# Splitting the 128 tokens of a core into two chunks of 64, eight chunks apart, and gathering the first chunk's expert rows while the second half of the recurrence is computed

## The chip, the cores and the metric

The kernel runs on the 8 cores of one Trainium2 chip. Every core runs the same program on its own data, and there is no traffic between the cores. The metric is the device time in microseconds of the slowest core.

## What is computed

The block takes 1024 tokens of width 1024 (float32). Cut to what matters here:

```python
h = rmsnorm(x)                                   # per token
q, z, i, gate, swq, swkv = split(h @ w_in)       # 512 + 512 + 512 + 512 + 512 + 256 columns
# recurrence, 4 heads of 128, S is 128 x 128 per head, strictly causal over all tokens
f = lb + (1 - lb) * sigmoid(z);  k = 1 - f
S_t = diag(f_t) S_(t-1) + k_t v_t^T;  o_t = S_t^T silu(q)_t
# windowed attention: 8 heads of 64, a token sees its own chunk of 64 and the chunk before
x = x + concat(norm(o) * silu(gate), windowed) @ w_out
# retrieval: per token 8 heads, each picks 16 rows of a table of 16384 by two sets of 128 keys
e = top16 by (top16(q1 . keys1) + top16(q2 . keys2));  g = softmax(scores)
x = x + sum over the 128 rows e of  g * gelu(u[e] . h2) * v[e]          # h2 = rmsnorm(x)
out = rmsnorm(x)
```

A row of the table (`peer_uv`, u and v side by side) is 8 KB, and each of a core's 128 tokens needs 128 rows: 134 MB per core are gathered from DRAM.

## The kernel before

A core owns 128 tokens that follow one another. Since the recurrence runs over all tokens before them and the cores don't speak to each other, each core computes keys, forget factors and values of the seven blocks of 128 tokens ahead of its own again (for the first cores they are zeros), sums them into one state of four 128x128 matrices, and then does its own block: recurrence inside the block, attention, output projection. That is `mixer()`, lines 112 to 918. Only then comes `experts()`, lines 920 to 1284, with the queries, the selection and the gathers. Each engine has its own stream of instructions, written out in order; semaphores join them.

In the mixer a product of 512 columns is made as three products of rounded halves (line 728), so weights and tokens are first split into a high and a low part by ScalarE (lines 545, 553, 559), VectorE (321, 327) and GpSimd (272 to 284). Per block VectorE caps the forget projection (line 335), ScalarE takes Exp, Ln and Exp of it (line 565 is the last), VectorE makes keys and forget factors in five passes of 128x512 (line 344 among them), TensorE sums the logarithms from the block's end, ScalarE takes an Exp, and TensorE adds keys times values to the state.

In the expert stage one **slot** is one of the 128 rows of every token. GpSimd issues the gather of a slot, 128 rows of 8 KB or 1.05 MB, into a ring of 12 buffers that reuses the memory of the weights (line 991). VectorE takes 128 dot products with the u half (line 1145), ScalarE takes Gelu for four slots at a time (1209), multiplies by the gate (1214) and makes a diagonal matrix (1221), and TensorE adds diagonal times the v half into two banks (1279), which frees the buffer. Between the dots VectorE selects the next head's rows (`choose`, lines 1026 to 1124). The very first gather, of slot 0, needs only the best row of head 0 (`lead_row`, line 1073).

```python
976  def gather(s):                                                  # GpSimd
...      if s >= RING: pool.wait_ge(S["vd"], s - RING + 1)
991      pool.indirect_dma_start(rings[s % RING], None, a["peer_uv"], ...)
1145 v.scalar_tensor_tensor(junk[:, slot % 2], u[slot % RING], 1.0, h2[:], ALU.mult, ALU.mult,
...                          accum_out=dots[:, slot:slot + 1]).then_inc(S["dot"], 1)
1209 s.step(f(acts[:, at], dots[:, at], ACT.Gelu))                  # four slots
1279 done = mm(bank(B_Y + half), diag[:, slot % DIAGS], vr[slot % RING][:, HALVES[half]], ...)
```

Of the kernel before, what the change touches and what calls it, by code (L numbers as in the profile page):

```python
# [8 lines left out]
F32R = mybir.dt.float32r  # L9
# [9 lines left out]
PRE = NCORES - 1  # L19
HG = 4  # L20
HW = HG * P
SW_HEADS, SW_KV, HD, CHUNK = 8, 2, 64, 64
GROUP = SW_HEADS // SW_KV
KV = 2 * SW_KV * HD
WIN = 2 * CHUNK
LEVELS = 7
PH, NKEYS, TOPK = 8, 128, 16
NHK = PH * TOPK
EPS = 1e-6
# [3 lines left out]
NEG = -3.0e38  # L33


# [3 lines left out]

NORMED = [PRE, 0, 1, PRE - 1] + list(range(2, PRE - 1))  # L40
OWN = 0

BATCHES = [slice(0, 1), slice(1, 3), slice(3, 5), slice(5, 1 + PRE)]


def norm_column(j):
    return NORMED.index(j)


def batch_of(column):  # L50
    return next(n for n, cols in enumerate(BATCHES) if column < cols.stop)


def shape_constants():
# [5 lines left out]
    level = np.zeros((P, LEVELS + 1, P), np.float32)  # L60
    for n in range(LEVELS):
        w = P >> (n + 1)
        same = (t[:, None] // (2 * w)) == (t[None, :] // (2 * w))
        level[:, n] = same & ((t[:, None] // w) % 2 == 0) & ((t[None, :] // w) % 2 == 1)
    level[:, LEVELS] = ident
    slopes = 2.0 ** (-8.0 * (np.arange(1, SW_HEADS + 1, dtype=np.float32) / SW_HEADS))
    alibi = np.zeros((P, SW_HEADS, WIN), np.float32)
    q = np.arange(CHUNK)[:, None]
    j = np.arange(WIN)[None, :]
    own_first = np.where(j < CHUNK, np.abs(q - j), q + WIN - j)  # L70
    in_order = np.abs(q + CHUNK - j)
    for h in range(SW_HEADS):
        alibi[:CHUNK, h] = -slopes[h] * own_first
        alibi[CHUNK:, h] = -slopes[h] * in_order
    first = alibi.copy()
    first[:CHUNK, :, CHUNK:] = -1e30
    iota = np.tile(np.arange(TOPK, dtype=np.float32), (P, 1))
    shared = {"c_ident": ident, "c_upto": upto, "c_later": later, "c_level": level, "c_iota": iota}
    return shared, first, alibi
# [24 lines left out]
def inverse_root(nc, s, r, x, tmp):  # L104

    s.step(nc.vector.tensor_tensor(tmp, r, r, ALU.mult))
    s.step(nc.vector.tensor_tensor(tmp, tmp, x, ALU.mult))
# [4 lines left out]
def mixer(nc, a, ident, xown, mixT, wa, wa_lo, wb, wb_lo, quarters, wout, ps, hand):  # L112

    with ExitStack() as right, ExitStack() as ctx:
        def sb(name, shape, dt=F32):
            return ctx.enter_context(nc.sbuf_tensor("m_" + name, shape, dt))

        def far(name, shape, dt=F32R):
            return right.enter_context(nc.sbuf_tensor("m_" + name, shape, dt, side="right"))

        def sem(name):
            return ctx.enter_context(nc.semaphore("m_" + name))

        wa_hi = far("wa_hi", [P, 2, DC, HW])
        wb_hi = far("wb_hi", [P, DC, HW])
        xo_hi, xo_lo = far("xo_hi", [P, DC, P]), far("xo_lo", [P, DC, P])
        window = far("window", [P, 2, SW_HEADS, P], F32)
        xhi, xlo = far("xhi", [P, 2, DC, P]), far("xlo", [P, 2, DC, P])

        g1c = sb("g1c", [P, DC])  # L130
        later, upto, ones = sb("later", [P, P]), sb("upto", [P, P]), sb("ones", [P, 1])
        tiny, unit, undo = sb("tiny", [P, 1]), sb("unit", [P, 1]), sb("undo", [P, 1])
        sink, esink = sb("sink", [P, SW_HEADS]), sb("esink", [P, SW_HEADS])
        lb2 = sb("lb2", [P, 2, HW])
        hgn = sb("hgn", [P, HW])
        stat = sb("stat", [P, 4, 1 + PRE])
        xg = sb("xg", [P, DC, P])
        xst = sb("xst", [P, D])
        xraw = sb("xraw", [P, DC, P])
        qg = sb("qg", [P, 2, HW])  # L140
        vown = sb("vown", [P, HW])
        swq = sb("swq", [P, GROUP, SW_KV, HD])
        swkv = sb("swkv", [P, 2, SW_KV * HD])
        ez, rz, ff, kk, vp, kd = (sb(n, [P, HW]) for n in ("ez", "rz", "ff", "kk", "vp", "kd"))
        btot = sb("btot", [P, HG])
        qT, kT = sb("qT", [P, HG, P]), sb("kT", [P, HG, P])
        bT, eb = sb("bT", [P, HG, P]), sb("eb", [P, HG, P])
        attn_o = sb("attn_o", [P, 2, HG, P])
        state = sb("state", [P, HG, P])
        ssum = sb("ssum", [P, 2, SW_HEADS])  # L150
        ostat = sb("ostat", [P, 3, HG])


        xprev = mixT[:, 0:HG].rearrange("p c t -> p (c t)").rearrange("p (c t) -> p c t", c=DC)
        qb = mixT[:, 0:HG]
        r_silu = attn_o[:, 1].rearrange("p h t -> p (h t)")
        e_silus = [place.rearrange("p h t -> p (h t)") for place in (attn_o[:, 0], mixT[:, HG:])]
        attn, oS = attn_o[:, 0], attn_o[:, 1]
        alibi, st = window[:, 0], window[:, 1]
        pT = alibi  # L160
        swqT, swkT = st[:, 0:GROUP], st[:, GROUP:GROUP + 2]


        stream = [wb[:, n * DC * HW:(n + 1) * DC * HW].rearrange("p (c n) -> p c n", c=DC) for n in range(2)]
        stream_lo = [wb_lo[:, n * DC * HW:(n + 1) * DC * HW].rearrange("p (c n) -> p c n", c=DC) for n in range(2)]
        HALF_OF = {"swq": 0, "q": 1, "swkv": 0, "gate": 1}
        taken = [0]

        def scratch(*shape):
            n = int(np.prod(shape))  # L170
            v = wb[:, taken[0]:taken[0] + n]
            taken[0] += n
            assert taken[0] <= DC * HW
            return v.rearrange("p (a b) -> p a b", a=shape[0])

        level = scratch(LEVELS + 1, P)
        pick = scratch(LEVELS + 1, P)
        dec, ke = scratch(LEVELS, P), scratch(LEVELS, P)
        kvmix = scratch(2, SW_KV * HD)

        def bank(n, k=1, heads=None):
            v = ps[:, n:n + k, :].rearrange("p a b -> p (a b)")
            return v if heads is None else v.rearrange("p (h t) -> p h t", h=heads)

        B_Z, B_I, B_PART, B_BTOT, B_SUF, B_KDV = 0, 1, 2, 3, 4, 5
        B_ZOWN = 3
        B_VOWN, B_CUM, B_KT, B_QT, B_SWQT, B_SWKT = 5, 2, 3, 2, 2, 6
        B_SW = (6, 7)
        B_SQ, B_PT, B_OT, B_LEVELS, B_O, B_ONT, B_OUT = 6, 6, 2, 6, 2, 3, 6

        names = "g1_in xg_in prev_in xown_in tables_in lb_in z0_in z1_in i0_in i1_in swq_in q_in swkv_in gate_in alibi_in level_in xst_in xraw_in"
        L = {n: sem(n) for n in names.split()}
# [9 lines left out]
        def _(sp):  # L202
            def columns_input(j):

                if j > 0:
                    sp.wait_ge(S["xlo"], j)
# [1161 lines left out]
```

## Time and profile before

| | us |
|---|---|
| runs shown, median of 3 | 631.84 (631.69 to 634.56) |
| the profiled execution, its own time | 630.99 |
| its span on the slowest cores (2 and 7) | 629.2 |
| spans of the eight cores | 621.1 to 629.2 |
| first gather issued on core 2 | 210.27 |

The views are of core 2. A row of a timeline or of the chain is start and length in us, engine, line, operation, result <- operands by the program's names, shape and count; in brackets stands the idle time before and what ended it. A row of the windows gives busy time of each engine in a stretch, with TensorE's granted clock (1.00 is 2.4 GHz, 0.50 is 1.2 GHz), the mean busy share of the 16 DMA engines and the rate they moved. Names that begin with m_ are the mixer's, with e_ the expert stage's.

### The profile page before, as it was taken

What the parts mean: (1) busy time and instruction counts of PE and PEld (TensorE: products, weight loads), DVE (VectorE), ACT (ScalarE), POOL (GpSimd) and SP (SyncE); (2) the same over time, 40 slices, a digit from 0 to 9 for tenths busy, and PEclk for the clock granted to TensorE, in tenths of its full rate; (3) what the DMA queues carried; (4) which work ended last, traced back from release to release, by engine and by line L of the source; (5) the groups of instructions that cost most, each with busy time, mean ns of one, the idle gap of its engine ahead of it and who ended that gap; (6) DMA issues with size and microseconds to landing.
All of it is one profiled execution on the core that took longest, in us unless ns stands there. A gap on an engine that the chain in (4) does not pass through costs nothing.

```text
span 629.2 us, 5078 instructions; the slowest of 8 cores (621.1 to 629.2 us)
## 1 busy us (share of the span) xinstructions
PE 486.6 (77%) x1624; PEld 284.6 (45%) x1624; DVE 387.4 (62%) x816; ACT 194.2 (31%) x473; POOL 200.4 (32%) x150
## 2 busy tenths in 40 slices
PE   0899989698999725996798597768578588756874
PEld 0688777587865602453345244325234233322331
DVE  4987588987963784383663665556457339434344
ACT  3638736133421213113311513311421323112113
POOL 1333560821000352442242153334143253433300
PEclk9899999888999857787687699779788897988788
DMA  8776434000997499999999999999999999999980
GB/s 262 234 242 227 151 101 167 1 33 2 299 328 276 145 312 333 349 340 347 334 324 338 343 345 338 336 332 342 341 344 347 324 337 336 346 341 344 324 335 33
DMA packets 26122, 171.99 MB, mean 273 GB/s; under 512 B 3312, under 2 KB 4720, under 8 KB 8048
## 3 DMA queue, kind: packets, MB, share of 16 engines
q0 software_dynamic: 18432, 134.23, 62.4%
q1 hardware_dynamic: 7664, 37.44, 18.1%
q8 instruction: 13, 0.21, 0.1%
q14 instruction: 13, 0.11, 0.1%
HBM read 171.13 MB, written 0.52 MB: 273 GB/s over the span
## 4 chain that ended last, share of the span: by engine, by line
PE 32%; DMA 25%; ACT 5%; issue 4%; DVE 2%; POOL 1%; DVEq 0%; POOLq 0%; ACTq 0%
PE ps L1279 26%; DMA wout<-peer_uv,e_rows 15%; DMA vring<-peer_uv,e_rows 10%; PE ps L1241 4%; ACT e_wts L1214 2%; PE ps L1256 1%; ACT e_diag L1221 1%; DVE e_junk L1145 1%; ACT L1191 1%; ACT e_acts L1209 1%; POOL uring L991 0%; PE ps L1249 0%; POOL wout L991 0%; ACT e_ss L1186 0%; ACT e_junk L1171 0%
## 5 line engine op out<-in xcount | busy, mean ns | idle before, releaser
L1279 PE MATMUL ps<-wb,e_diag 128*128 128x512 f32 x168 | 94.8, 719 | 48.0 <-ACT e_diag L1221 48.0
L1279 PE MATMUL ps<-wout,e_diag 128*128 128x512 f32 x160 | 90.4, 722 | 27.6 <-ACT e_diag L1221 27.6
L1279 PEld LDWEIGHTS ps<-wb,e_diag 128*128 128x128 f32 x168 | 37.9, 231 | 100.7 <-ACT e_diag L1221 53.6
L1279 PE MATMUL ps<-uring,e_diag 128*128 128x512 f32 x88 | 56.1, 796 | 29.3 <-ACT e_diag L1221 29.3
L1145 DVE SCALAR_TENSOR_TENSOR e_junk<-wb,e_h 128x1024 f32<-128x1024 f32 x42 | 51.1, 1225 | 42.7 <-DMA wb<-peer_uv,e_rows 42.0
L1145 DVE SCALAR_TENSOR_TENSOR e_junk<-wout,e_h 128x1024 f32<-128x1024 f32 x42 | 51.0, 1224 | 39.0 <-DMA wout<-peer_uv,e_rows 38.8
L991 POOL DMA_INDIRECT wb<-peer_uv,e_rows x41 | 44.5, 1085 | 84.1 <-PE ps L1279 78.1
L1279 PEld LDWEIGHTS ps<-wout,e_diag 128*128 128x128 f32 x160 | 36.4, 232 | 77.0 <-issue 45.1
L991 POOL DMA_INDIRECT wout<-peer_uv,e_rows x42 | 46.0, 1095 | 74.4 <-PE ps L1279 71.7
L1209 ACT ACTIVATE e_acts<-e_dots 128x4 f32<-128x4 f32 x32 | 6.6, 207 | 183.6 <-DVE e_junk L1145 183.6
L1279 PEld LDWEIGHTS ps<-uring,e_diag 128*128 128x128 f32 x88 | 21.7, 256 | 60.2 <-ACT e_diag L1221 33.7
L991 POOL DMA_INDIRECT uring<-peer_uv,e_rows x22 | 26.8, 1219 | 64.7 <-PE ps L1279 63.8
L728 PE MATMUL ps<-m_wa_hi,m_xhi 128*128 128x512 f32 x112 | 45.4, 406 | 0.1
L728 PE MATMUL ps<-m_wa_hi,m_xlo 128*128 128x512 f32 x112 | 44.3, 395 | 0.0
L728 PE MATMUL ps<-wa_lo,m_xhi 128*128 128x512 f32 x112 | 44.2, 395 | 0.0
L1279 PE MATMUL ps<-vring,e_diag 128*128 128x512 f32 x88 | 42.7, 631 | 0.0
L1221 ACT ACTIVATE e_diag<-ident,e_wts 128x128 f32<-128x128 f32 x126 | 40.3, 390 | 1.1
L1145 DVE SCALAR_TENSOR_TENSOR e_junk<-vring,e_h 128x1024 f32<-128x1024 f32 x22 | 26.8, 1227 | 20.3 <-DMA vring<-peer_uv,e_rows 19.5
L1145 DVE SCALAR_TENSOR_TENSOR e_junk<-uring,e_h 128x1024 f32<-128x1024 f32 x22 | 26.8, 1224 | 20.1 <-DMA uring<-peer_uv,e_rows 19.7
L1122 DVE TENSOR_REDUCE e_zsum<-e_gates 128x1 f32<-128x16 f32 x8 | 1.4, 169 | 53.8 <-ACT e_gates L1191 53.8
L272 POOL TENSOR_TENSOR m_xraw<-m_xraw,m_g1c 128x1024 f32<-128x1024 f32 x7 | 17.4, 2481 | 45.5 <-DMA m_xraw<-xT 45.5
L991 POOL DMA_INDIRECT vring<-peer_uv,e_rows x22 | 25.0, 1135 | 16.1 <-PE ps L1279 15.0
(250 smaller groups left out, 805.5 us busy)
## 6 DMA issues: line engine op xcount, KB each, us to landing
wout<-w_out SPq DMA_DIRECT2D x1, 4096.0 KB, 16.7
wa<-w_query SPq DMA_DIRECT2D x2, 2048.0 KB, 13.8
m_xraw<-xT SPq DMA_DIRECT2D x7, 512.0 KB, 10.0
m_xst<-x SPq DMA_DIRECT2D x7, 512.0 KB, 4.3
wa<-w_z SPq DMA_DIRECT2D x2, 1024.0 KB, 10.9
wa<-w_i SPq DMA_DIRECT2D x2, 1024.0 KB, 16.8
wb<-w_swq SPq DMA_DIRECT2D x1, 2048.0 KB, 12.9
wb<-w_q SPq DMA_DIRECT2D x1, 2048.0 KB, 16.3
```

Of the source, the lines that this page charges most:

```text
L272: nc.gpsimd.tensor_tensor(xraw[:], xraw[:], g1c[:].unsqueeze(2).broadcast_to([P, DC, P]), ALU.mult).then_inc(S["xs"], 1)
L728: done = mm(out, xv[:, c, :], wv[:, c, :], start=(c == 0 and m == 0), stop=(c == DC - 1 and m == 2))
L991: pool.indirect_dma_start(rings[s % RING], None, a["peer_uv"], bass.IndirectOffsetOnAxis(ap=at, axis=0)).then_inc(uv_in[s % RING], 16)
L1122: s.step(v.reduce_sum(zsum[:, 0:1], gates[:, h, :], AX_X))
L1145: v.scalar_tensor_tensor(junk[:, slot % 2], u[slot % RING], 1.0, h2[:], ALU.mult, ALU.mult, accum_out=dots[:, slot:slot + 1]).then_inc(S[" ...
L1191: f(gates[:, h, :], gates[:, h, :], ACT.Exp).then_inc(S["gx"], 1)
L1209: s.step(f(acts[:, at], dots[:, at], ACT.Gelu))
L1214: done = s.mark(f(wts[:, slot:slot + 1], gates[:, h, k:k + 1], ACT.Copy, scale=acts[:, slot:slot + 1]))
L1221: f(diag[:, slot % DIAGS], ident[:], ACT.Copy, scale=wts[:, slot:slot + 1]).then_inc(S["diag"], 1)
L1241: done = mm(bank(B_Q + h % 2)[:, n * P:(n + 1) * P], w[:, c, at:at + P], hT[:, c, :], start=(c == 0), stop=(c == DC - 1))
L1256: done = mm(bank(B_Y + half), mixT[:, c, :], wout[:, c, HALVES[half]], start=False, stop=(c == HG - 1))
L1279: done = mm(bank(B_Y + half), diag[:, slot % DIAGS], vr[slot % RING][:, HALVES[half]], start=(slot == 0), stop=(slot == ON_PE - 1))
```

## The change

`mixer()` and `experts()` become one `build()`, rewritten throughout. What it does:

- **Tokens.** A core owns two chunks of 64 tokens, eight chunks apart. The padded sequence of a core is eight blocks of 128, and the own chunks are the second halves of blocks 3 and 7. The blocks are taken in the order 3, 2, 1, 0, then 7, 6, 5, 4; the first four give the state ahead of the first chunk, and the next four are added to the state after it.
- **Products** are plain float32 products (lines 1106, 1119, 1202); the split into halves and its passes are gone. Work on the own tokens has 64 instead of 128 columns or rows: queries beside gate (1202), the levels within the chunk (level decays 874, weights 462), the output projection (1327).
- **Slots.** There are 64 slots for each chunk, still 128 in all and 1.05 MB each: a slot holds one row of each of 64 tokens for two heads (a **unit** is such a pair of heads, four units a chunk). The dot is made in place (line 624), Gelu for one slot at a time (929), the diagonal is 128x64 (935), and the two products of a slot go to the two halves of a bank (1392). The ring has 5 buffers instead of 12, and lies where the query, gate and window weights lay.
- **Order.** The first chunk's mixer, selection and first gather come before the second half of the recurrence. The instructions of blocks 4 to 7 are written between slots 0 and 55 on TensorE, ScalarE and VectorE. The selection of a unit, 16 steps, is done in four pieces behind slots 7 to 10 of each 16. Query weights and keys of later units, token blocks and the table of the window's biases are loaded while gathers run (SP's list, line 230 and after).
- **Functions of ScalarE.** A set of functions with Exp and Ln in it is loaded by hand at the start, and again after slot 127. In between each change to Exp, Ln or Gelu loads a table of its own: 60 loads in the whole program, 36 of them between slots 8 and 39; before there were 17 in all.

The diff, cut to what the steps of the prediction use:

```diff
-LEVELS = 7
+LEVELS = 6
+RING = 5
+DIAGS = 8
+ORDER = [3, 2, 1, 0, 7, 6, 5, 4]
...
-        RING, DIAGS, SET = 12, 8, 4
...
-            three_products(out, (xo_hi, xo_lo), (wa_hi[:, k], wa_lo[:, k]), (S["wa_lo"], 2 * k)).then_inc(S[done_sem], 1)
+                for c in range(lo, hi):
+                    done = mm(bank(B_Z), x2[:, XBUF[n], c, :], wzi[:, 0, c, :], start=(c == 0), stop=(c == DC - 1))
...
+                for c in range(DC):
+                    mm(bank(B_PART[g])[0:T], own[:, c, :], w_q[:, c, :], start=(c == 0), stop=(c == DC - 1))
+                    done = mm(bank(B_PART[g])[OWN], own[:, c, :], w_gate[:, c, :], start=(c == 0), stop=(c == DC - 1))
...
+                if s >= RING:
+                    pool.wait_ge(S["vd"], s - RING + 1)
+                elif s == 0:
+                    pool.wait_ge(S["part"], 2)
+                elif s == 2:
+                    pool.wait_ge(S["swkv"], 2)
...
+            def slot(n):                                   # VectorE
+                dve.wait_ge(uv_in[n % RING], 16 * (n // RING) + 16)
+                v.scalar_tensor_tensor(u[n % RING], u[n % RING], 1.0, h2[g], ALU.mult, ALU.mult,
+                                       accum_out=dots[:, n:n + 1]).then_inc(S["dot"], 1)
+                if k < PH and k != UNITS and 7 <= at < 11:
+                    for step in range(4 * (at - 7), 4 * (at - 7) + 4):
+                        choose(k, step)
...
+            slots(0, 7)
+            window_scores(1)
+            slot(7)
+            cap(4)
+            slots(8, 12)
+            keys_and_forget(4)
+            window_probs(1)
...
+            slots(36, 40)
+            decayed_keys(7)
+            add_to_later(7)
...
+            def exps(n):                                   # ScalarE
+                act.wait_ge(S["cap"], n + 1)
+                s.step(f(ez[:], ez[:], ACT.Exp))
+                s.step(f(rz[:], ez[:], ACT.Ln, bias=unit[:], scale=LN_SCALE))
+                f(rz[:], rz[:], ACT.Exp, bias=undo[:], scale=-1.0).then_inc(S["ex"], 1)
+            def slot(n):
+                act.wait_ge(S["dot"], n + 1)
+                s.step(f(dots[:, n:n + 1], dots[:, n:n + 1], ACT.Gelu))
+                s.step(f(wts[:, n % DIAGS:n % DIAGS + 1], gates[:, k, at:at + 1], ACT.Copy, scale=dots[:, n:n + 1]))
+                if n >= DIAGS:
+                    act.wait_ge(S["vd"], n - DIAGS + 1)
+                f(diag[:, n % DIAGS], pair[:, 0:T], ACT.Copy, scale=wts[:, n % DIAGS:n % DIAGS + 1]).then_inc(S["diag"], 1)
...
+            def slot(n):                                   # TensorE
+                for half in range(2):
+                    done = mm(bank(B_ACC[g])[half * T:(half + 1) * T], diag[:, n % DIAGS], vr[n % RING][:, half * HW:(half + 1) * HW],
+                              start=(m == 0), stop=(m == NHK // 2 - 1))
+                done.then_inc(S["vd"], 1)
```

On ScalarE, the expert stage had before (a gate's Exp with its table, then four slots at once with the Gelu table):

```order
L1186 ACTIVATE e_ss<-ps,e_stat 128x256
L1191 ACT_TABLE_LOAD
L1191 ACTIVATE e_gates<-e_gates 128x16
L1209 ACT_TABLE_LOAD
L1209 ACTIVATE e_acts<-e_dots 128x4
L1214 ACTIVATE e_wts<-e_gates,e_acts 128x1 x4
L1221 ACTIVATE e_diag<-ident,e_wts 128x128 x4
```

Now, at the place where block 4's forget projection is taken between slots 7 and 8 (`ez` and `rz` are the two buffers of that step), it has:

```order
L929 ACTIVATE dots<-dots 128x1
L932 ACTIVATE wts<-gates,dots 128x1
L935 ACTIVATE diag<-pair,wts 128x64
L791 ACT_TABLE_LOAD
L791 ACTIVATE ez<-ez 128x512
L792 ACT_TABLE_LOAD
L792 ACTIVATE rz<-ez,unit 128x512
L793 ACT_TABLE_LOAD
L793 ACTIVATE rz<-rz,undo 128x512
L929 ACT_TABLE_LOAD
L929 ACTIVATE dots<-dots 128x1
L932 ACTIVATE wts<-gates,dots 128x1
L935 ACTIVATE diag<-pair,wts 128x64
```

Each slot now has its own Gelu, and a pass of the recurrence stands between two slots with a table ahead of every function.

On VectorE, the expert stage had between two dots a piece of the selection of the next head alone:

```order
L1145 SCALAR_TENSOR_TENSOR e_junk,e_dots<-wb,e_h 128x1024
L1039 MAX_INDEX e_i<-e_v,e_rest 128x8 x2
L1103 CAST e_i12f<-e_i 128x32
L1104 TENSOR_TENSOR e_cand<-e_v 128x256
L1026 MAX e_best<-e_cand 128x8
L1145 SCALAR_TENSOR_TENSOR e_junk,e_dots<-vring,e_h 128x1024
L1031 MAX_INDEX e_besti<-e_best,e_cand 128x8
L1032 MATCH_REPLACE e_rest<-e_best,e_cand 128x256
```

Now, around slots 14 to 20, it has the recurrence's passes there (`kk` and `ff` are keys and forget factors of block 5, `pick` and `attn` the weights inside the own chunk):

```order
L624 SCALAR_TENSOR_TENSOR pool,dots<-pool,h 128x1024 x2
L462 TENSOR_TENSOR pick<-ps,level 64x448
L463 TENSOR_REDUCE attn<-pick 64x64
L395 SCALAR_TENSOR_TENSOR ff<-ez,rz 128x512
L396 SCALAR_TENSOR_TENSOR kk<-ff,rz 128x512
L397 TENSOR_TENSOR kk<-kk,lb 128x512
L398 TENSOR_TENSOR ff<-ez,kk 128x512
L399 TENSOR_TENSOR ff<-ff,lb 128x512
L624 SCALAR_TENSOR_TENSOR pool,dots<-pool,h 128x1024 x3
L454 TENSOR_TENSOR qb<-qT,dec 128x64
L455 TENSOR_TENSOR pick<-dec,kT 128x384
L456 TENSOR_TENSOR dec<-dec,qT 128x384
```

The five passes of a block's keys, which stood ahead of all gathers, now stand between two slots' dots, behind ScalarE's three functions of the same block.

## Rows read from the trace of the kernel before

**Rows 1.** The page of core 2: engines; DMA queues (packets, MB, share)
```profile
PE 474.9 (75%) x1624; PEld 278.6 (44%) x1624; DVE 387.5 (62%) x816; ACT 194.0 (31%) x473; POOL 203.6 (32%) x150
q0 software_dynamic: 18432, 134.23, 62.5%
q1 hardware_dynamic: 7664, 37.44, 18.3%
```

**Rows 2.** Windows of core 2, columns in the first line; the last: line 1145 alone
```profile
core 2: us, PE busy (x) PEld busy (x) DVE busy (x) ACT busy (x) POOL busy (x), PEclk, DMA share, GB/s
0.00:20.00 20.00, 3.66 (x9) 3.00 (x10) 10.65 (x10) 7.17 (x5) 5.33 (x6) 1.00 0.85 279
120.00:140.00 20.00, 17.58 (x78) 14.49 (x79) 16.79 (x29) 6.70 (x10) 6.16 (x3) 0.83 0.07 26
216.00:616.00 400.00, 286.47 (x680) 131.75 (x680) 219.09 (x536) 97.85 (x314) 145.30 (x127) 0.84 0.98 333
230.00:610.00 380.00, 280.73 (x668) 129.57 (x669) 203.49 (x484) 96.09 (x311) 134.04 (x118) 0.84 0.99 338
...
216.00:616.00 400.00, 155.74 (x255) 0.84 0.98 333
```

**Rows 3.** Chain of waits, core 2: start us, us, what; around first gathers, and end
```profile
209.83 0.15 DVE e_lead_row L1073
...
588.60 26.62 DMA wout<-peer_uv,e_rows
615.25 1.25 DVE e_junk L1145 x2
618.18 2.86 PE ps L1279 x6
```

**Rows 4.** Timeline, GpSimd and DVE: start us, us; and the issues' time to landing
```profile
184.91 1.12 DVE L370 SCALAR_TENSOR_TENSOR m_state<-m_state,m_btot,ps 128x128 f32<-128x128 f32 x4 [1.25 <-PE ps L770]
...
210.27 1.11 POOL L991 DMA_INDIRECT wb<-peer_uv,e_lead_row  x1 [63.80 <-DVE e_lead_row L1073]
...
wb<-peer_uv,e_lead_row POOLq DMA_INDIRECT x1, 5.6
```

**Rows 5.** Timeline of TensorE at full granted clock: start us, us
```profile
65.20 0.39 PE L728 MATMUL ps<-wa_lo,m_xhi 128*128 128x512 f32 x1
65.44 0.39 PE L728 MATMUL ps<-m_wa_hi,m_xlo 128*128 128x512 f32 x1
...
88.24 1.59 PE L817 MATMUL ps<-m_window 64*64 64x128 f32 x32 [1.35 <-ACT m_window L664]
...
192.91 7.11 PE L1256 MATMUL ps<-wout,mixT 128*128 128x512 f32 x16 [0.30 <-PEq L114]
202.53 3.81 PE L1241 MATMUL ps<-e_hT,wb 128*128 128x128 f32 x32 [1.08 <-DVE e_hT L1133]
...
484.34 3.70 PE L1279 MATMUL ps<-wout,e_diag 128*128 128x512 f32 x8 [1.88 <-ACT e_diag L1221]
487.88 3.60 PE L1279 MATMUL ps<-wb,e_diag 128*128 128x512 f32 x8
```

**Rows 6.** VectorE, line 344: duration ns min/median/max, first and last start
```profile
L344 DVE TENSOR_TENSOR m_kk<-m_kk,m_lb x8: 691/693/4949, 40.5 to 174.3; 128x512 f32<-128x512 f32 x8
```

**Rows 7.** ScalarE by shape: busy us, mean ns | idle before
```profile
L1221 ACT ACTIVATE e_diag<-ident,e_wts 128x128 f32<-128x128 f32 x126 | 40.3, 390 | 1.1
L1214 ACT ACTIVATE e_wts<-e_gates,e_acts 128x1 f32<-128x1 f32 x128 | 27.2, 283 | 1.0
L565 ACT ACTIVATE m_rz<-m_ez,m_unit 128x512 f32<-128x512 f32 x8 | 5.8, 724 | 0.3
```

**Rows 8.** Timeline of ScalarE at a gate, in the gather stage
```profile
492.51 1.28 ACT L1191 ACT_TABLE_LOAD   x1
493.80 0.21 ACT L1191 ACTIVATE e_gates<-e_gates 128x16 f32<-128x16 f32 x1
494.03 1.28 ACT L1209 ACT_TABLE_LOAD   x1
```

More of the change, by code:

```diff
@@ L8 @@
 F32 = mybir.dt.float32
-F32R = mybir.dt.float32r
 U32 = mybir.dt.uint32
@@ L65, in shape_constants @@
[L65 to L74, printed above, removed]
+        w = T >> (n + 1)
@@ new lines, in _ @@
+            slot(21)
+            decayed_keys(5)
+            add_to_later(5)
+            slot(22)
+            weights(1, 1)
+            slot(23)
+            cap(6)
+            slot(24)
+            scale_x(7)
+            slots(25, 28)
+            decayed(1, 2)
+            keys_and_forget(6)
+            slots(28, 30)
+            weights(1, 2)
+            slots(30, 32)
+            decayed_keys(6)
+            add_to_later(6)
+            decayed(1, 3)
+            slot(32)
+            weights(1, 3)
@@ new lines, in _ @@
+            slot(33)
+            cap(7)
+            slots(34, 36)
+            keys_and_forget(7)
+            slots(36, 40)
+            decayed_keys(7)
+            add_to_later(7)
+            slots(40, 43)
+            dve.wait_ge(S["stp"], BLOCKS)
+            dve.wait_ge(S["bt_sb"], 2)
+            for h in range(HG):
+                done = v.scalar_tensor_tensor(state[:, h, :], state[:, h, :], btot[:, h:h + 1],
+                                              bank(B_KDV, 1, HG)[:, h, :], ALU.mult, ALU.add)
@@ new lines, in _ @@
+            done.then_inc(S["state"], 1)
+            slots(43, 46)
+            outputs(1)
+            slots(46, 48)
+            mixed(1)
+            slots(48, 50)
+            first_x(1)
+            slots(50, 52)
+            turned_x(1)
+            inverse_norm(1, B_Y[1])
+            slots(52, 56)
+            for at in range(4):
+                for step in range(4 * at, 4 * at + 4):
+                    choose(UNITS, step)
+                slot(56 + at)
+            slots(60, 67)
+            last_x(0)
@@ L1193, in _, with slots, total_decays @@
+            def slots(lo, hi):
+                for n in range(lo, hi):
+                    slot(n)
+            def total_decays(g):
+                act.wait_ge(S["bt"], g + 1)
+                if g > 0:
+                    act.wait_ge(S["state"], 2)
+                f(btot[:], bank(B_QT[g])[:, 0:HG], ACT.Exp).then_inc(S["bt_sb"], 1)
+            nc.scalar.preload_act_table_set("natural_log_exp_and_others")
             squares(0)
-            for h in range(2):
-                queries(h)
-                scores(h)
+            squares(1)
@@ new lines, in slots, with quarters_of @@
+            def slots(lo, hi):
+                for n in range(lo, hi):
+                    slot(n)
+            def quarters_of(project, n, first):
+                for piece in range(4):
+                    slot(first + piece)
+                    project(n, 2 * piece, 2 * piece + 2)
+            forgets(0)
+            forgets(1)
+            keys_turned(0)
+            suffix(0)
+            total_decays(0)
+            values(0)
+            suffix(1)
+            values(1)
+            state_step(0)
@@ L1366 @@
     result = run_bass_kernel_spmd(nc, maps, core_ids=list(range(NCORES)))
-    return np.concatenate([result.results[c]["out"] for c in range(NCORES)], 0).reshape(1, SEQ, D)
+    both = np.stack([result.results[c]["out"].reshape(2, T, D) for c in range(NCORES)], 1)
+    return both.reshape(1, SEQ, D)
```

2081 lines of the change are left out of this document (1134 added, 947 removed).

## The prediction

> **What bounds the kernel now.** I read the page first. No engine is busy all the time, and the 128 gathers alone move 134 MB [rows 1]. The windows tell why: the program has two stages with different limits. From 216 us to 616 us the DMA engines are busy 0.98 of the time, and in the steady part they are at 0.99 and 338 GB/s [rows 2]; a gather of 1.049 MB then takes 1.049 / 0.339 = 3.09 us, and 128 of them 395.5 us. VectorE has 219 us of work in those 400 us, of which the dots are 155.7 us for 128, 1.216 us each [rows 2]; TensorE and ScalarE wait for it. So the gather stage is bound by bytes, and the change leaves these bytes as they are. Ahead of that the memory is nearly idle: between 120 and 140 us it moves 26 GB/s [rows 2]. The chain of waits runs through the row of the first gather at 209.83 us, ends in 26.6 us of DMA and leaves DMA with the last dots at 615.25 us, 14.0 us before the end of the span at 629.2 us [rows 3]. What the change can win is therefore the time until the first gather goes out, 210.27 us now [rows 4]; what it can lose is the full rate behind it.
>
> The sum goes against the profiled execution: 630.99 us for a span of 629.2, so 1.8 us lie around the span. The median of the runs shown, 631.84 us, is 0.13% above it.
>
> **Part 1: until the first gather.** Steps, by rows; where the trace has no such shape, I scale by columns.
> (a) Loads up to the squares' fifth input are 13.1 MB. The first 20 us move 279 GB/s [rows 2], so the inverse norm of the second batch can't start before 47 us.
> (b) Block 1 after it: the root 2.0, the cap 0.7, three ScalarE functions 3 x 0.724 [rows 7], a decay pass 0.7, six VectorE passes of 0.69 [rows 6] with the logarithm, together 10.5: 57.5 us.
> (c) TensorE: a plain float32 product of 512 columns comes every 0.44 us (eight in 484.34 to 487.88), a rounded one every 0.24 us (65.20 to 65.44), so a projection goes from 24 x 0.24 = 5.8 us to 8 x 0.44 = 3.5 us and loses its splits [rows 5]. Products on 64 columns of the array go in pairs to two halves of a bank. If pairs overlap, two cost one: the nearest row has 32 products of 64x64 with 128 columns in 1.59 us, where 32 full ones take 3.81 us [rows 5], so small tiles do overlap. I take pairs as one; if they don't, it is about 12 us more up to here. Values of block 1, 3.5; a state step and suffix 1.4; queries beside gate 3.5 (7.0 unpaired); window projection 3.6; block 2's forget projection 3.5: 73 us.
> (d) VectorE's passes and ScalarE's functions of blocks 2 and 3, one behind the other, down to the keys of block 3: 20.7 us, so 94 us.
> (e) Four heads inside the chunk: weights 1.6, decayed keys and queries 1.2, waits 0.9, by columns from the 0.69 us pass: 14.8 us, so 108.5 us.
> (f) From the state to the lead row takes 25.1 us now (184.91 to 209.98 [rows 3, 4]). The output projection falls from 7.11 us for 16 products to 1.8 (half the columns of the array, pairs), and the queries from 3.81 to 1.7 [rows 5]; two more turns and copies add 1.0: 18.7 us.
> That gives 128 us for the first gather, 82 us earlier than now. It can't be far below 108 us (no step of (e) and (f) vanishes); unpaired products and TensorE's lower clock would make it 140 to 150.
>
> **Part 2: the stream.** From issue to landing the first gather took 5.6 us [rows 4], 3.1 of it transfer: 2.5 us to add once. Then 395.5 us of gathers. Into the same stretch now fall loads that lay ahead of all gathers: four quarters of the query weights (8.4 MB), keys, two token blocks, the biases and small ones, 11.0 MB, or 32.4 us at 340 GB/s. They have no other cover: DMA is the bound there.
>
> **Part 3: what the interleaved half costs.** The blocks' work lies mainly between slots 7 and 39, 33 slots, 102 us of gathers. VectorE has there 33 dots, 40 us; two selections of (219.1 - 155.7) / 7 = 9.0 us [rows 2], 18 us; and the passes of four blocks: five for keys, the cap, two decays, weights, sums of logarithms, about 38 us. Together 96 us. ScalarE has 33 times a Gelu, a gate product of 0.283 and a diagonal below 0.390 [rows 7], about 0.9 us a slot, 29 us; some 25 us of functions and copies for the blocks, each 0.72; and 36 table loads of 1.28 us, 46 us: 100 us. TensorE has 64 projections' products, 28 us, up to 29 us for the slots and some 15 us more. So three engines are nearly as full as the DMA, and the ring of five lets a delay of only 6.5 us pass: 5 x 3.09 = 15.5, less the loop through dot 1.25, ScalarE 0.9, TensorE 0.9, the wake-ups, and 5.6 us for the next gather.
> A block makes such a delay: its three functions come with three loads, 6.0 us on ScalarE, while the next dots' Gelu waits behind them; then VectorE is held by five passes, 3.5 us, ahead of a dot of 1.25 us. That is about 10.8 us from cap to the next free buffer, some 5.5 us more than the engine's own slack in the stretch allows to be made up (102 - 96). Four blocks: 22 us of stall. The bounds: 0, if all of it stays inside the ring; 94 us, if VectorE and ScalarE took strict turns (96 + 100 - 102). I take 22, nearer to the lower end, since each engine's slots run on between two blocks: from the rows of the expert stage, VectorE and ScalarE do overlap there.
>
> On ScalarE the trace shows a load of 1.28 us and the next function 0.01 us behind it, at 492.51 and 493.80 [rows 8]; it shows no pause behind the load. The Trainium skill, ScalarE: Activation LUTs, section What ACT_TABLE_LOAD costs, says that a switch costs the load, about 1283 ns, and in addition a drain of about 1380 ns, so calls should be batched by set and not by function; the load agrees with the row, the drain is not seen in it. By the page as an estimate the 36 switches would cost 50 us more on ScalarE.
>
> **Part 4: the tail.** Now 14.0 us from the last landing: dot 1.25, the last products 2.86 [rows 3], the norm in two halves, output. After the change one slot is last and both halves of the tokens stand on 64 partitions each, so final passes have 512 columns instead of 1024: I take 10.5 us. The bounds are 9 and 14.
>
> **Sum.** 128 + 2.5 + 395.5 + 32.4 + 22 + 10.5 = 590.9 us of span, with 1.8 us 592.7; on the median's scale 593 us. The same formula for the kernel before (210.3 + 2.5 + 395.5 + 14 = 622.3) falls 6.9 us short of its 629.2; most of that is a hole with one gather under way, which weight loads fill after the change.
>
> **Rivals.**
> - *No stall:* the ring carries all blocks. For it: the sums of work are all below the 102 us of DMA. Against: they are below by less than 6%. 593 - 22 = 571 us. Chance 0.15.
> - *Late start:* unpaired products or the lower clock in blocks 0 to 3 put the first gather at 140. For it: TensorE's granted clock was 0.83 in the stretch from 120 to 140 us [rows 2]. 605 us. Chance 0.10.
> - *A switch of function costs more than its load shows:* ScalarE would become the bound of slots 7 to 39, and with a second 1.28 us for each of 36 loads has 146 us for them in place of 100: some 20 to 28 us beyond the stall above. 613 to 621 us. It is the page's rule; the row at 493.80 speaks against it. Chance 0.06.
> - *Slower, turns:* in slots 7 to 39 dots wait for ScalarE's functions and Gelus for VectorE's passes, so that the ring is empty most of the time. A stall of 94 us in place of 22 gives 665 us. It decides at a stall of 60 us, a slot period of 4.9 us there in place of 3.1. For it: VectorE's and ScalarE's order is fixed, five buffers instead of twelve, and TensorE at its lower clock (about 1 us a product) would be late too. Against: the path of one block is 10.8 us, and there are only four. Chance 0.10.
> - *It doesn't do what it says:* the first half waits for loads until about 160 us, so that little lies beside the gathers. 593 + 32 = 625 us. Chance 0.04.
> The forecast has 0.55.
>
> **How the numbers follow.** About 0.5% is what a measurement of this kernel can tell from no change, 3.2 us. Faster by more: forecast, no stall, late start, the switch, and the better part of the rest, 0.85; slower: the turns and a tenth of the late ends, 0.11; within 0.5%: 0.04. The range must leave out at most 0.2: the turns above and the lucky ends below. Low: no stall, and the first gather a few us earlier, 568. High: the late start with the switch or with 20 us more of stall, 626.
>
> **What would show it.** The lead gather near 128 us; from there the DMA share near 1 but for dips at the blocks; the dots of slots 64 to 127 every 3.1 us; 3 loads of 1.28 us and three functions of 0.72 at each block, a dot some 5 us late behind five VectorE passes; 10 us after the last dot's wait. It is wrong if the first gather goes out after 160 us, if slots 7 to 39 take over 4.9 us each, or if the later slots don't return to 3.1 us.

## The result and the profile after

The changed kernel is slower: the ratio of its time to that of the kernel before is 1.0545 (interval 1.051 to 1.058), so about 666.6 us against 632. Forecast were 593 us, with 568 to 626 as the range. Executions in which the cores of one die ran at a lower clock, as in two of the four here, are left out of the ratios, and the profile of e9 below, which is of that kind, is read on core 3, of the other die. The profiled execution took 666.59 us; its slowest core (core 3) has a span of 664.8 us.

The page of core 3, engines and then the DMA share and rate in 40 slices of 16.6 us:

```profile
PE 471.7 (71%) x1822; PEld 180.9 (27%) x1822; DVE 334.2 (50%) x782; ACT 265.8 (40%) x627; POOL 154.0 (23%) x137
...
DMA  8992337503899797866969988789999999999992
GB/s 226 313 328 110 120 94 264 220 32 110 284 338 345 255 325 247 257 227 212 301 204 286 339 311 284 259 269 325 321 312 323 336 348 326 338 337 340 342 333 95
```

The memory runs at its full rate in the 12th and 13th slice, from 183 to 216 us, and then for good only from the 28th on, from about 449 us. Between the 14th and the 27th, where chunk 1's slots and the second half of the recurrence share the engines, it falls to between 204 and 290 GB/s again and again. From the 4th to the 10th slice, ahead of the first gather, it moves 32 to 264 GB/s; before, too, it had little to do there [rows 2].

The two stretches of slots, as VectorE's dots (duration ns min/median/max, first and last start):

```profile
L624 DVE SCALAR_TENSOR_TENSOR pool<-pool,h x64: 1212/1222/1244, 180.7 to 449.0; 128x1024 f32<-128x1024 f32 x64
...
L624 DVE SCALAR_TENSOR_TENSOR pool<-pool,xblk x64: 1218/1225/1227, 452.6 to 652.9; 128x1024 f32<-128x1024 f32 x64
```

Chunk 2 has a dot every 200.3 / 63 = 3.18 us. Chunk 1 has one every 268.3 / 63 = 4.26 us. The windows from the dot of slot 7 to that of slot 40, from there to the first dot of chunk 2, and in chunk 2:

```profile
core 3: us, PE busy (x) PEld busy (x) DVE busy (x) ACT busy (x) POOL busy (x), PEclk, DMA share, GB/s
...
210.20:355.90 145.70, 122.21 (x456) 45.53 (x455) 95.24 (x219) 95.97 (x176) 38.55 (x33) 0.92 0.79 257
355.90:452.60 96.70, 58.68 (x252) 23.84 (x252) 49.35 (x128) 41.38 (x107) 25.06 (x24) 0.73 0.90 296
...
460.00:650.00 190.00, 116.68 (x368) 27.93 (x364) 100.35 (x240) 66.80 (x205) 66.07 (x58) 0.63 0.99 333
```

The DMA engines are idle for about 31 us in slots 7 to 39 (0.21 of 145.7) and for about 10 us in slots 40 to 63 (0.10 of 96.7). In slots 7 to 39 VectorE and ScalarE have 95 and 96 us of work, about as priced in the prediction; TensorE has 122 us where the prediction had 72 at most.

The start, in GpSimd's timeline:

```profile
168.87 1.11 POOL L344 DMA_INDIRECT pool<-peer_uv,lead_row  x1 [24.59 <-PE ps L1203]
```

The first gather goes out at 168.87 us, 41.4 us earlier than before [rows 4] and 40.9 us later than forecast. The wait in brackets is not for the lead row but for TensorE: the ring lies on the query and gate weights, so the gather must wait until chunk 2's queries and gate are done with them.

Term by term against the sum of the prediction (us, profiled execution):

| term | forecast | measured | off by |
|---|---|---|---|
| first gather issued | 128 | 168.9 | +40.9 |
| from there to the first dot | 5.6 | 11.8 | +6.2 |
| first dot to last dot (2.5 + 395.5 + 32.4 + 22 - 5.6) | 446.8 | 472.2 | +25.4 |
| last dot to the end | 10.5 | 11.9 | +1.4 |
| span | 590.9 | 664.8 | +73.9 |

Against the kernel before the balance is: the first gather 41.4 us earlier, from it to the last dot 484.0 us in place of 405.0, the tail 2.1 us shorter; that is the 35.6 us by which the span grew.

### The profile page after: what moved, and what is told of

The parts are those of the page before. It is cut to its first block, busy times and chain, and to the rows that moved or that the text cites. A ratio compares the mean times of both kernels' runs of the same rounds, so it can differ in the third digit from the quotient of the medians.

```text
span 664.8 us, 5625 instructions; the slowest of 8 cores (651.4 to 664.8 us)
## 1 busy us (share of the span) xinstructions
PE 471.7 (71%) x1822; PEld 180.9 (27%) x1822; DVE 334.2 (50%) x782; ACT 265.8 (40%) x627; POOL 154.0 (23%) x137
## 4 chain that ended last, share of the span: by engine, by line
PE 40%; DMA 25%; DVE 13%; ACT 13%; SPq 4%; issue 3%; POOL 1%; POOLq 0%; DVEq 0%
DMA pool<-peer_uv,rows 20%; PE ps L1392 11%; PE ps L1119 6%; PE ps L1106 5%; DVE pool L624 5%; PE ps L1355 4%; DMA wout<-x 4%; SPq L230 4%; PE ps L1202 2%; DMA pool<-peer_uv,lead_row 2%; ACT L929 2%; ACT diag L935 2%; ACT wts L932 1%; PE ps L1327 1%; ACT dots L929 1%
## 5 line engine op out<-in xcount | busy, mean ns | idle before, releaser
L1392 PE MATMUL ps<-pool,diag 128*64 128x512 f32 x512 | 192.6, 845 | 146.7 <-ACT diag L935 146.7
L344 POOL DMA_INDIRECT pool<-peer_uv,rows x127 | 143.2, 1128 | 330.7 <-PE ps L1392 321.9
L624 DVE SCALAR_TENSOR_TENSOR pool<-pool,xblk 128x1024 f32<-128x1024 f32 x64 | 78.2, 1225 | 88.5 <-DMA pool<-peer_uv,rows 88.2
L1392 PEld LDWEIGHTS ps<-pool,diag 128*64 128x64 f32 x512 | 33.3, 170 | 276.0 <-ACT diag L935 256.6
L624 DVE SCALAR_TENSOR_TENSOR pool<-pool,h 128x1024 f32<-128x1024 f32 x64 | 77.0, 1222 | 40.6 <-DMA pool<-peer_uv,rows 38.3
L1106 PE MATMUL ps<-wzi,xblk 128*128 128x512 f32 x128 | 66.9, 665 | 24.3 <-DVE ez L386 14.0
L1119 PE MATMUL ps<-wzi,xblk 128*128 128x512 f32 x128 | 68.4, 676 | 0.0
L935 ACT ACTIVATE diag<-pair,wts 128x64 f32<-128x64 f32 x128 | 44.5, 348 | 4.2
L1106 PEld LDWEIGHTS ps<-wzi,xblk 128*128 128x128 f32 x128 | 25.4, 211 | 56.3 <-issue 55.9
L932 ACT ACTIVATE wts<-gates,dots 128x1 f32<-128x1 f32 x128 | 37.7, 294 | 4.2
L1119 PEld LDWEIGHTS ps<-wzi,xblk 128*128 128x128 f32 x128 | 25.3, 212 | 36.3 <-issue 36.1
L781 ACT ACTIVATE wout<-wout 128x1024 f32<-128x1024 f32 x10 | 10.5, 1049 | 32.3 <-DMA wout<-x 31.9
L1203 PE MATMUL ps<-pool,xblk 128*64 128x512 f32 x32 | 14.1, 594 | 0.0
L1202 PE MATMUL ps<-pool,xblk 128*64 128x512 f32 x32 | 14.1, 594 | 0.0
## 6 DMA issues: line engine op xcount, KB each, us to landing
wout<-x SPq DMA_DIRECT2D x8, 512.0 KB, 12.7
```

The source lines that it names most:

```text
L624: v.scalar_tensor_tensor(u[n % RING], u[n % RING], 1.0, h2[g], ALU.mult, ALU.mult, accum_out=dots[:, n:n + 1]).then_inc(S["dot"], 1)
L932: s.step(f(wts[:, n % DIAGS:n % DIAGS + 1], gates[:, k, at:at + 1], ACT.Copy, scale=dots[:, n:n + 1]))
L935: f(diag[:, n % DIAGS], pair[:, 0:T], ACT.Copy, scale=wts[:, n % DIAGS:n % DIAGS + 1]).then_inc(S["diag"], 1)
L1106: done = mm(bank(B_Z), x2[:, XBUF[n], c, :], wzi[:, 0, c, :], start=(c == 0), stop=(c == DC - 1))
L1119: done = mm(bank(B_I), x2[:, XBUF[n], c, :], wzi[:, 1, c, :], start=(c == 0), stop=(c == DC - 1))
L1202: mm(bank(B_PART[g])[0:T], own[:, c, :], w_q[:, c, :], start=(c == 0), stop=(c == DC - 1))
```

## What the rows show of the two large terms

TensorE's timeline of the first half, at full granted clock (the forget projection of block 2, and one column step of the queries beside the gate):

```profile
76.62 0.64 PE L1202 MATMUL ps<-pool,xblk 128*64 128x512 f32 x1
76.62 0.64 PE L1203 MATMUL ps<-pool,xblk 128*64 128x512 f32 x1
77.10 0.59 PE L1202 MATMUL ps<-pool,xblk 128*64 128x512 f32 x1
...
93.01 7.13 PE L1106 MATMUL ps<-wzi,xblk 128*128 128x512 f32 x16
```

A projection is eight products in the code (line 1106 in a loop over eight column steps), and the row counts 16: **a plain float32 product is two records of 0.44 us each, 0.89 us in all**. That also holds for the row from which the prediction took its price [rows 5]: its x8 are the four products of two slots, not eight products. A projection therefore costs 7.1 us, twice the 3.5 us of step (c), and more than the 5.8 us of 24 rounded ones. Products on half the columns do pair: 1202 and 1203 start together, and the next pair comes 0.43 to 0.48 us later.

The chain of waits, and TensorE's timeline, at the norms' second batch:

```profile
25.88 24.35 DMA wout<-x
50.25 1.15 ACT wout L781 x2
51.40 0.62 ACT ffo L799
```

```profile
43.77 1.10 PE L1179 MATMUL ps<-ident,kk 64*128 64x64 f32 x8
52.06 1.97 PE L1132 MATMUL ps<-ffo,later 64*64 64x512 f32 x4 [7.19 <-ACT ffo L799]
...
55.75 9.22 PE L1119 MATMUL ps<-wzi,xblk 128*128 128x512 f32 x16
66.36 1.12 PE L1134 MATMUL ps<-ff,later 128*128 128x512 f32 x2 [1.39 <-ACT ff L799]
...
68.47 7.13 PE L1119 MATMUL ps<-wzi,xblk 128*128 128x512 f32 x16
...
104.23 8.83 PE L1106 MATMUL ps<-wzi,xblk 128*128 128x512 f32 x16
```

Step (a) had the load (47 us; it lands at 50.25), but not what stands behind it: ScalarE's list has the squares of that input ahead of block 0's logarithm, so the logarithm, ready since about 40 us, waits for a load that it doesn't need, and TensorE with it. Block 0's value projection (55.75) stands behind this wait, and block 1's work (66.36) behind that.

ScalarE's timeline at block 4's functions, between slots 7 and 8:

```profile
215.02 0.63 ACT L791 ACTIVATE ez<-ez 128x512 f32<-128x512 f32 x1 [0.59 <-DVE ez L386]
215.66 1.28 ACT L792 ACT_TABLE_LOAD   x1
216.96 0.72 ACT L792 ACTIVATE rz<-ez,unit 128x512 f32<-128x512 f32 x1
217.70 1.28 ACT L793 ACT_TABLE_LOAD   x1
219.00 0.72 ACT L793 ACTIVATE rz<-rz,undo 128x512 f32<-128x512 f32 x1
219.73 1.28 ACT L929 ACT_TABLE_LOAD   x1
221.03 0.20 ACT L929 ACTIVATE dots<-dots 128x1 f32<-128x1 f32 x1
```

and GpSimd's behind it:

```profile
224.25 0.94 POOL L344 DMA_INDIRECT pool<-peer_uv,rows  x1 [8.43 <-PE ps L1392]
```

The dot of slot 8 had been ready since 216.1 us (line 624 starts at 214.90); its Gelu comes at 221.03, and GpSimd waits 8.43 us for the buffer. This is the delay that Part 3 described, at the place that it named.

## Experiments

All are edits of the changed kernel. In the table, "first gather", "first dot" and "last dot" are of the slowest core of the profiled execution (e9: of core 3); the ratio is to the kernel before on the same chip, with its interval (the changed kernel has 1.0545).

| kernel | ratio | first gather | first dot | last dot | first to last dot |
|---|---|---|---|---|---|
| changed kernel | 1.0545 (1.051 to 1.058) | 168.9 | 180.7 | 652.9 | 472.2 |
| e1_no_tables | 1.0226 (1.0192 to 1.026) | 166.7 | 178.6 | 631.6 | 453.0 |
| e2_few_products | 1.0523 (1.0495 to 1.0551) | 165.6 | 178.4 | 647.8 | 469.4 |
| e3_both | 1.0066 (1.0037 to 1.0095) | 167.4 | 179.2 | 619.5 | 440.3 |
| e4_sequential | 713.6 and 714.0 us | 166.5 | 269.2 | 701.4 | 432.2 |
| e5_few_first | 1.0308 (1.0291 to 1.0325) | 152.9 | 165.0 | 637.0 | 472.0 |
| e6_one_table | 1.0344 (1.0326 to 1.0363) | 167.2 | 179.2 | 639.0 | 459.8 |
| e7_small_loads | 1.0322 (1.0301 to 1.0344) | 166.8 | 176.8 | 636.4 | 459.6 |
| e8_ring4 | 1.0883 (1.0862 to 1.0903) | 166.2 | 178.7 | 670.8 | 492.1 |
| e9_few_all | 1.0226 (1.0153 to 1.0299) | 142.4 | 160.6 | 628.9 | 468.3 |
| e10_early_norms | 1.0145 (1.0085 to 1.0205) | 155.5 | 168.3 | 629.7 | 461.4 |
| e11_merged | 1.0259 (1.0214 to 1.0304) | 154.8 | 167.5 | 629.7 | 462.2 |

One theory was that the stall of chunk 1 comes from table loads on ScalarE, another that it comes from TensorE's products, a third that the ring or the order is at fault; the late start was a matter of its own.

**e1_no_tables.** The Gelu is a copy, so that no table is changed between slots.

```diff
-                s.step(f(dots[:, n:n + 1], dots[:, n:n + 1], ACT.Gelu))
+                s.step(f(dots[:, n:n + 1], dots[:, n:n + 1], ACT.Copy))
```

> Leaves out the Gelu (a copy of the dot stands in its place), so that ScalarE never changes its table between two slots: 1 or 2 loads in place of 60. If the table loads hold up the slots (in the changed kernel 41 us of DMA idle time lie between the first dot and the last of chunk 1), about half of that goes: 640 to 652 us. If TensorE's products alone set the pace there: 660 us or more. The start of the first gather should stay at 169 us in both cases.

The ratio falls by 0.032, about 20 us, and the start is unchanged: the table theory holds for half of what is lost between the dots. Windows of e1 and then of the changed kernel, at the blocks:

```profile
core 7: us, PE busy (x) PEld busy (x) DVE busy (x) ACT busy (x) POOL busy (x), PEclk, DMA share, GB/s
180.00:340.00 160.00, 143.12 (x585) 56.14 (x585) 106.62 (x241) 56.36 (x169) 47.76 (x40) 0.96 0.89 297
```

```profile
180.00:340.00 160.00, 133.34 (x535) 52.02 (x535) 95.26 (x208) 91.80 (x178) 42.81 (x36) 0.92 0.84 278
```

ScalarE's work falls from 91.8 to 56.4 us, and TensorE's grows to 143 of 160: with the loads gone TensorE is by far the fullest engine.

**e2_few_products** and **e3_both.** Blocks 4 to 7 take only the first and the last of the eight column steps of the forget and value projections; e3 has the copy in place of the Gelu as well.

```diff
+def PIECES(n, lo, hi):
+    return [c for c in range(lo, hi) if not (n >= 4) or c in (0, DC - 1)]
...
-                for c in range(lo, hi):
+                for c in PIECES(n, lo, hi):
```

> Leaves out six of the eight products of the forget and the value projection of blocks 4 to 7 (48 products of 0.89 us, 43 us of TensorE between slots 3 and 37). If TensorE's products set the pace there: 640 to 652 us, first gather unchanged at 169 us. If the table loads alone do: 660 us or more.

> Both left out, the Gelu's table and the six of eight products. If these two make all the stall of chunk 1, nearly all of the 41 us of DMA idle time goes: 622 to 632 us. If the ring of five buffers or the order of the instructions is what stalls: 640 us or more.

Alone, 43 us less of TensorE's work is worth 0.0022, which the intervals do not part from nothing. On top of the missing loads it is worth another 0.016, 10 us, beyond e1. So the loads came first, and the products were the next limit close behind them. Part of what e2 left out was also given back by the clock (window of e2):

```profile
core 0: us, PE busy (x) PEld busy (x) DVE busy (x) ACT busy (x) POOL busy (x), PEclk, DMA share, GB/s
180.00:340.00 160.00, 105.58 (x451) 38.88 (x451) 97.97 (x212) 92.83 (x183) 40.36 (x36) 0.78 0.79 274
```

The granted clock of the stretch falls from 0.92 to 0.78 of 2.4 GHz, and TensorE's busy time by 28 us only, in the whole program by 27 (444.4 us for 471.7). With both left out the kernel comes to 1.0066: even then it is no faster than the kernel before, since the first gather goes out at 167 us.

**e4_sequential.** The same work, but the second half's steps stand ahead of slot 0 on TensorE, ScalarE and VectorE; the query weights of unit 3 and its keys are loaded later, so that the token blocks ahead of them in SP's list are not held up.

```diff
-            slots(0, 7)
             window_scores(1)
-            slot(7)
             cap(4)
-            slots(8, 12)
             keys_and_forget(4)
...
+            slots(0, 46)
             outputs(1)
```

> The same work, but blocks 4 to 7 are computed ahead of slot 0 on TensorE, ScalarE and VectorE (the five gathers that the ring holds still go out early). If lying beside the gathers hides most of the second half, this is slower: the second half alone is about 100 us (8 projections of 7.1 us and what the first half shows besides), so 169 + 100 + 12 to the first dots, 400 us of slots, 12 of tail: 685 to 700 us. If the interleaving loses as much as it hides, it is 666 us or less.

It takes 47 us more. The second half alone needs 269.2 - 180.7 = 88.5 us to the first dot, and the span from first to last dot falls from 472.2 to 432.2 us. So the interleaving does what the change says: it hides 88.5 us at the price of 40.0. The expected time was too low, 685 to 700 us for 714, since the time from first to last dot did not come down to 400 us: 7.3 MB of loads, the query weights of unit 3 and of chunk 2 above all, lie in that stretch, 22 us at 338 GB/s; the other 10 us were not followed.

**e5_few_first** and **e9_few_all.** e5 takes three of the eight column steps in blocks 0 to 3; e9 also two of the eight in the projections of the own tokens.

```diff
-                for c in range(lo, hi):
+                for c in PIECES(n, lo, hi):           # c in (0, HC, DC - 1) for n < 4
...
-                for c in range(DC):                   # queries beside gate, window; e9 alone
+                for c in (0, DC - 1):
```

> Leaves out five of the eight products of the forget and the value projection of blocks 0 to 3: 8 projections x 5 x 0.89 us, 36 us of TensorE ahead of the first gather. If plain products set the late start (169 us in place of the 128 forecast), the first gather goes out at 138 to 146 us and the time falls by about as much, to 638 to 645 us. If loads or the chain through VectorE and ScalarE set it, the first gather stays above 160 us and the time above 655.

> Beyond the five of eight products of blocks 0 to 3, this leaves out six of the eight column steps of the own tokens' projections (queries beside gate, window) in both halves: 2 x 5.2 + 5.5, 16 us less of TensorE ahead of the first gather. If TensorE still sets the start, the first gather moves from 152.9 us to about 137 and the time from 650 to 634 to 638 us. If the chain through VectorE, ScalarE and the loads has taken over, the gather stays above 147 us and the time above 644.

In e5 the first gather comes 16 us earlier and the time falls by 0.024, 15 us: it follows the start one to one, but 36 us of products bought only 16, neither as much as the theory nor as little as its rival had. Part of the difference is seen in e5's timeline of TensorE: the wait for block 0's logarithm has grown from 7.19 to 10.44 us, so what was left out ahead of that wait is not won.

```profile
49.77 1.97 PE L1136 MATMUL ps<-ffo,later 64*64 64x512 f32 x4 [10.44 <-ACT ffo L803]
```

In e9 the first gather comes at 142.4 us, and there it is the lead row that releases it:

```profile
142.37 1.11 POOL L348 DMA_INDIRECT pool<-peer_uv,lead_row  x1 [19.99 <-DVE lead_row L569]
```

But the first dot follows only 18.2 us after it, where e5 has 12.1: in that time 3.5 MB of other loads move beside the gathers, in e5 2.1 MB. So of the 10.5 us by which the gather is earlier than in e5, 4.4 us arrive at the first dot. First to last dot takes 468.3 us, 3.7 us less than in e5. The gather lies between the two expectations; the times, 644.7 to 653.5 us, fit the second. The interval of the ratio is too wide to say more than that the gain over e5 is at most about 10 us; whether a start at 142 us is given back in full stays open.

**e6_one_table.** Computes everything. The set with Exp and Ln is loaded by hand ahead of groups of them, and block 5's functions stand behind block 4's decay: 47 loads in place of 60.

```diff
+            nc.scalar.preload_act_table_set("natural_log_exp_and_others")
             window_exps(1)
             exps(4)
...
+            nc.scalar.preload_act_table_set("natural_log_exp_and_others")
             decay_suffix(4)
             level_decays(1, 0)
+            exps(5)
```

> Computes everything. The set that has Exp and Ln together is loaded by hand ahead of each group of Exp and Ln of the second half, and block 5's three functions stand right behind block 4's decay: 47 table loads in place of 60. Leaving out 58 loads with the Gelu gave 20 us. If it is the loads, 13 less of them, nearly all at the blocks, give 5 to 12 us: 653 to 660 us. If it was the Gelu itself or something else that the copy changed, no gain: 663 us or more.

The ratio falls by 0.020, 12.7 us for 13 loads, a little over the expected range. The Trainium skill, ScalarE: Activation LUTs, section Table sets: the hidden batching unit, says that Exp and Ln both stand in that set and that calls should be grouped by set; here that rule holds, at about 1 us for a load of 1.28. The drain that the same page of the Trainium skill adds in its section What ACT_TABLE_LOAD costs is not in the rows of the changed kernel: Exp ends at 215.65, the load begins at 215.66, the next function 0.02 us after its end.

**e7_small_loads.** Loads one eighth of the query weights of units 1, 3, 6 and 7.

```diff
-                load(wq_of[unit], a["w_query"][QUARTER[unit]], wq_in[unit])
+                cs = slice(0, 1 if unit > 0 and unit != 2 else DC)
+                load(wq_of[unit][:, cs], a["w_query"][QUARTER[unit]][:, cs], wq_in[unit])
```

> Leaves out seven eighths of four of the six loads of query weights (units 1, 3, 6, 7; 7.3 MB, 21.6 us at 340 GB/s), which come while gathers run. The prediction priced such loads at full, without cover: then 643 to 648 us. If they fall into the time in which the stalled slots leave the DMA engines idle, they cost little: 658 us or more.

The ratio falls by 0.022, 14 us of the 21.6 priced: between the two theories. The slots 0 to 7 take 3.42 us each in place of 4.22, the slots 40 to 63 3.72 in place of 4.05, and those in between as long as before. So two thirds of these bytes had no cover, as the prediction had it. That the other third moved while stalled slots left the DMA engines free is not shown.

**e8_ring4.** `RING = 4`.

> Computes everything, with four buffers in the ring in place of five. If the slots stall because the ring can't bridge the bursts (slack of 5 x 3.09 less a loop of 9 us falls from 6.5 to 3.4 us), it is slower by 10 us or more, nearly all in chunk 1: 676 us or more. If ScalarE's and TensorE's total work sets the pace there, the fifth buffer is worth little: 664 to 672 us.

It is 0.034 slower, 21 us, so the ring's slack counts. But not where it was expected: chunk 1's dots take 276.3 us in place of 268.3, and chunk 2's, where no block's work lies, 212.4 in place of 200.3:

```profile
L624 DVE SCALAR_TENSOR_TENSOR pool<-pool,h x64: 1215/1225/1227, 178.7 to 455.0; 128x1024 f32<-128x1024 f32 x64
...
L624 DVE SCALAR_TENSOR_TENSOR pool<-pool,xblk x64: 1218/1225/1253, 458.4 to 670.8; 128x1024 f32<-128x1024 f32 x64
```

**e10_early_norms** and **e11_merged.** Both compute everything. e10 is e6 with the second batch of norms freed: its inputs are loaded ahead of the query and gate weights, and block 0's logarithm stands ahead of the squares. e11 puts four more pairs of table changes together, 39 loads.

```diff
+            squares_input(3)
+            squares_input(4)
             load(w_q, a["w_q"], L["q_in"])
             load(w_gate, a["w_gate"], L["gate_in"])
-            squares_input(3)
-            squares_input(4)
...
+            log_forget(0)
             squares(2)
             squares(3)
             squares(4)
-            log_forget(0)
```

> Computes everything: the kernel with one table for Exp and Ln (47 loads), and besides the second batch of norms earlier: the inputs of its squares are loaded ahead of the query and gate weights, and block 0's logarithm stands ahead of those squares on ScalarE instead of behind them, so that TensorE doesn't wait from 44.9 to 52.1 us. If the loads' order is what holds up block 1, the first gather goes out at 157 to 162 us in place of 167 and the time falls by as much, from 652.4 to 643 to 648 us. If TensorE's order takes the time back later, there is no gain: 650 us or more.

> Computes everything: the kernel with early norms, and four more pairs of table changes put together (a gate's Exp with block 4's functions, a gate's Exp with block 6's, block 6's decay with block 7's functions, block 7's decay with the state's): 39 loads in place of 47. If each load at the blocks is worth about 1 us, as the 13 before were (12.6 us), the ratio to the kernel before falls by 0.010 to 0.013, to 1.001 to 1.005, 632 to 636 us on this chip's scale. If these lie in time in which ScalarE waits anyway, it stays at 1.012 or above.

In e10 the wait of 7 us is gone (TensorE's timeline) and the first gather goes out 11.7 us earlier than in e6:

```profile
41.44 1.10 PE L1186 MATMUL ps<-ident,kk 64*128 64x64 f32 x8
42.47 1.08 PE L1139 MATMUL ps<-ffo,later 64*64 64x512 f32 x4
```

```profile
155.50 1.11 POOL L344 DMA_INDIRECT pool<-peer_uv,lead_row  x1 [24.58 <-PE ps L1210]
```

The ratio is 1.0145, the best of the versions that compute everything; it does not beat the kernel before. e11 missed: eight loads less gave nothing (462.2 us between the dots for 461.4). Its ratio is higher, but not all of that is the kernel: the kernel before ran from 629.4 to 638.3 us on e10's chip, and in microseconds e10 takes 641.8 to 643.4 and e11 643.5 to 646.8. Two reasons remain, and no run parts them. The eight loads may lie where ScalarE waits anyway, as the expectation's rival had it; or the moved functions, which now stand later or in longer bursts between two slots, cost what the loads saved.

## Why the prediction was wrong

- **The bound.** Right for chunk 2 (0.99 DMA share, 3.18 us a slot) and for the kernel before. The gain could only come from the start, as it said.
- **Step (c) of Part 1 failed**, by reading the row's count as products. It had a plain product of 512 columns at 0.44 us, where it is 0.89, and so took the change of arithmetic for a saving of 2.3 us a projection, where it costs 1.3 more. By TensorE's timeline above, step (c) ends at 100 us in place of 73, which is 27 of the 40.9 us: it begins at 66.4 us in place of 57.5, and takes 33.8 us in place of 15.5, of which its four projections alone have 14 more (7.0 to 7.3 us each where 3.5 or 3.6 stood). e5 shows that the products of blocks 0 to 3 alone hold the first gather by 16 us; pairs do overlap, so the doubt that the text had was the wrong one.
- **Steps (a) and (f) left out two waits.** The logarithm behind the squares on ScalarE (e10: 11.7 us with the earlier loads), which is a part of the 27 us, and the gather's own wait for chunk 2's queries and gate, 168.87 us against a lead row at 163.3: 5.4 us. Both stand in the program's order, not in a duration. What is left of the 40.9 us, about 8, lies in (d) to (f); in (f) the output projection took 3.65 us where 1.8 stood, and the queries 3.69 where 1.7 stood.
- **Part 2** had the 11 MB of loads right in kind: e7 finds two thirds of what it took out. The first gather's 11.8 us to its dot in place of 5.6 belongs here too: 2.1 MB of loads move beside 1.4 MB of gathers in that time.
- **Part 3 had the mechanism and the wrong size.** ScalarE's functions with their loads hold up the slots at each block; the stall was 22 us and should have been about 40, by the comparison with e4 and by the idle time of the DMA engines in chunk 1. Some 10 of these lie in slots 40 to 63, for which the sum had no stall. The loads make 20 of it (e1), the products 10 more once the loads are gone (e3); the last 10 were not taken apart. The bound of TensorE's work there, 72 us at most, was again at half price: with products at 0.89 us the 64 of the projections take 57 us instead of 28.
- **The rivals.** The late start was the right kind and too small (140 us for 169); its reasons were not the main cause: products do pair, and the lower clock is there but small. At a granted clock of 0.77 and 0.81 two projections took 9.22 and 8.83 us in place of 7.13, together 3.8 us. The slower rival's 665 us is near the result by chance: its mark, over 4.9 us a slot, was not reached (145.7 / 33 = 4.42 in slots 7 to 39), and its stall of 94 us was not seen. The rival that it doesn't do what it says is out: e4 shows 88.5 us hidden at a price of 40. That a switch of function costs more than its load shows is not seen: 13 loads less were worth 12.7 us (e6).
- **Where the gain went.** 41.4 us of an earlier start were won. The loads that lay ahead of all gathers before, and the stalls of chunk 1, made the way from first gather to last dot 79.0 us longer.

## What to carry to other kernels

Check the count of a row against the loop in the code before dividing by it: a product of one data type may be one record and of another two, and one wrong unit price ran through the start, the stall and the choice of rivals. Where an engine's list is written by hand, look for work that stands behind a wait that it doesn't need; one such wait moved the first gather by 11.7 us here, about what thirteen table loads were worth. To hide work beside a stream that is bound by memory, price every engine in that stretch again: what was free beside an idle memory (loads, table switches, a shorter ring) is paid there.

## What the runs showed of the hardware

- A plain float32 product of 128x512 shows as two records of 0.44 us each at full clock, 0.89 us in all, where a rounded one comes every 0.24 us [rows 5]: nearly four times as long.
- With six of eight products left out of a stretch the granted clock there fell from 0.92 to 0.78, so that 48 products less (43 us at full clock) became 27 us less busy time.
- A ring of four buffers instead of five cost chunk 2, which has nothing but slots and selections, 12 us of 200.
